# A mixture-of-experts stage written out by whole experts, with 16 KB of contiguous weights a partition

### What does this kernel compute?

```python
D_MODEL, SEQ, N_GROUPS, EXPERTS_PER_GROUP, N_EXPERTS, TOP_K, D_EXPERT = 1024, 256, 4, 4, 16, 2, 512

def hierarchical_moe(h, w_rg, b_rg, w_re, b_re, w_e_gate, w_e_up, w_e_down):
    ...   # grp, expert and gate of each token; its rows in blocks of one expert
    def expert_block(args):
        xb, e = args
        u = jax.nn.silu(xb @ w_e_gate[e]) * (xb @ w_e_up[e])
        return u @ w_e_down[e]
    y_rows = lax.map(expert_block, (x_rows, block_e)).reshape(R, D)
    y = jax.ops.segment_sum(y_rows.astype(jnp.float32) * row_gate[:, None], row_tok, num_segments=N + 1)[:N]
```

### What was edited?

A round becomes a whole expert: four chunks of gate and up (512 inner columns) of the next expert, four transposes, and two chunks of the down product. The loops over rounds are written out. For gate and up, partition p now holds rows 8p to 8p+7 of the matrix instead of rows p, p+128, ..., so that its 8 KB in a chunk are contiguous in memory (two transfers of 4 KB a partition); the gathered tokens are laid out to match by reading `y` with a stride of eight elements. VectorE takes 1536 of the 2048 columns of the low split in this stage. The down product has one pair of PSUM banks instead of two, and a window's scatter is done in two parts, one for each tile of tokens, between the chunks of the round after.

```diff
+EXPERTS = 16
+LO_V_MOE = 1536
+def gate_up_chunk(e, c):
+    return START["moe"] + (c if e == 0 else 6 * e - 2 + c)
+def down_chunk(e, i):
+    return START["moe"] + (6 * e + 8 + i if e < EXPERTS - 1 else 6 * EXPERTS - 2 + i)
+def lo_split(n):
+    return LO_V_MOE if START["moe"] <= n < START["moe"] + 6 * EXPERTS else LO_V
...
+        def expert_gate_up(e, c):
+            w = (a["w_expert_gate"], a["w_expert_up"])[c // 2][0][e].rearrange("(p k) c -> p (k c)", k=KD)
+            at = CHUNK * (c % 2)
+            return [(slice(1024 * i, 1024 * i + 1024), w[:, at + 1024 * i:at + 1024 * i + 1024].unsqueeze(1), 1)
+                    for i in range(2)]
+        def expert_down(e, i):
+            return full_rows(a["w_expert_down"][0][e], 2 * i)
...
 # TensorE
+                def scatter(w, t):
+                    bank = 6 if t == 0 or w < WINDOWS - 1 else 2
+                    if t == 0:
+                        pe.wait_ge(slot_y_lo, w + 1)
+                    elif bank == 6:
+                        pe.wait_ge(scatter_taken, NT * w + 1)
+                    for half in range(2):
+                        for part in slot_y:
+                            last = pe.matmul(psum[:, bank + half, :], pickT[:, w, t, :], part[:, 512 * half:512 * half + 512],
+                                             start=part is slot_y[0], stop=part is slot_y[1])
+                    last.then_inc(scattered, 1)
+                def turn_hidden(e):
+                    pe.wait_ge(hid_done, NT * (e + 1))
+                    for f in range(4):
+                        last = pe.transpose(psum[:, 2 * (e % 2), f * P:f * P + P], expert_hid[:, e % 2, f * P:f * P + P], ident)
+                    last.then_inc(hid_turned, 1)
+                def step(e):
+                    w = e // 4 - 1
+                    gate_up_chunk_of(e + 1, 0)
+                    gate_up_chunk_of(e + 1, 1)
+                    if e == 6:
                         gather(2, (0, 1))
+                    turn_hidden(e)
+                    if e % 4 == 0 and e:
+                        scatter(w, 0)
+                    gate_up_chunk_of(e + 1, 2)
+                    gate_up_chunk_of(e + 1, 3)
+                    if e % 4 == 0 and e:
+                        scatter(w, 1)
+                    if e == 6:
                         gather(2, (2, 3))
+                    down_sum(e)
...
-                    with pe.Fori(0, 3) as it:
-                        step(w, 8 * w, it)
-                        step(w, 8 * w + 1, it)
...
+                for e in range(EXPERTS - 1):
+                    step(e)
+                turn_hidden(EXPERTS - 1)
+                down_sum(EXPERTS - 1)
+                scatter(WINDOWS - 1, 0)
+                scatter(WINDOWS - 1, 1)
...
 # ScalarE
+                def gated(e):
+                    act.wait_ge(weights_used, gate_up_chunk(e, 1) + 1)
+                    act.activation(expert_silu[:, e % 2, :], psum[:, 2 * (e % 2), :], ACT.Silu,
+                                   scale=slotv[:, e // 4, 16:17]).then_inc(silu_done, NT)
...
-                act.activation(y_hi, y[:, :, :], ACT.Copy).then_inc(gained_hi, 1)
+                act.activation(y_hi.rearrange("p t (k q) -> p t k q", k=KD), y.rearrange("p t (q k) -> p t k q", k=KD),
+                               ACT.Copy).then_inc(gained_hi, 1)
...
 # VectorE, and GpSimd with slice(lo_split(n) ..., CHUNK)
-                dve.tensor_tensor(w_lo[:, n % SPLIT, 0:LO_V], raw[:, n % RAW, 0:LO_V],
-                                  w_hi[:, n % SPLIT, 0:LO_V].bitcast(F32), ALU.subtract).then_inc(lo_v_done, 1)
+                c = slice(0, lo_split(n) if it is None else LO_V)
+                dve.tensor_tensor(w_lo[:, n % SPLIT, c], raw[:, n % RAW, c], w_hi[:, n % SPLIT, c].bitcast(F32),
+                                  ALU.subtract).then_inc(lo_v_done, 1)
...
+                def hidden(e):
+                    dve.wait_ge(silu_done, NT * (e + 1))
+                    dve.wait_ge(weights_used, gate_up_chunk(e, 3) + 1)
+                    dve.scalar_tensor_tensor(expert_hid[:, e % 2, :], psum[:, 2 * (e % 2) + 1, :], slotv[:, e // 4, e:e + 1],
+                                             expert_silu[:, e % 2, :], ALU.mult, ALU.mult).then_inc(hid_done, NT)
...
+                def step(e):
+                    n, w = gate_up_chunk(e + 1, 0), e // 4 - 1
+                    if e % 4 == 0 and e:
+                        take_slot_y(w)
+                    split_through(n + 3)
...
+                    split_through(n + 4)
+                    take_hidden(e)
+                    if e % 4 == 0 and e:
+                        take_scatter(w, 0)
+                    split_through(n + 5)
+                    hidden(e + 1)
+                    if e % 4 == 0 and e:
+                        take_scatter(w, 1)
...
+                    split_through(n + 8)
```

More of the change, by code:

```diff
@@ L43 @@
 FF_GROUPS = 2816 // GROUP
-MOE_GROUPS = 16 * 512 // GROUP
+EXPERTS = 16
+LO_V_MOE = 1536
 WINDOWS = 4
@@ L50 @@
 PHASES = [("mix_in", 12), ("mem_kv", 4), ("mix_out", 4), ("cross_q", 2), ("cross_out", 2),
-          ("moe", 3 * MOE_GROUPS), ("ffn1_0", 3 * FF_GROUPS), ("diff_in", 12), ("diff_out", 4),
+          ("moe", 6 * EXPERTS), ("ffn1_0", 3 * FF_GROUPS), ("diff_in", 12), ("diff_out", 4),
           ("ffn2_0", 3 * FF_GROUPS), ("ffn1_1", 3 * FF_GROUPS), ("na_in", 12), ("na_out", 4),
@@ L275, in two_blocks @@
         over_y = region(2048, 1024)
+        expert_silu, expert_hid = (z.rearrange("p r t f -> p r (t f)") for z in (silu, hid))
+        expert_h_hi, expert_h_lo = (z[:, :, :, :].rearrange("p r f s -> p r (f s)").rearrange("p r (f s) -> p r f s", f=4)
+                                    for z in (h_hi, h_lo))
         over_silu, over_hidT, over_hid = fb[:, 0:512], fb[:, 512:1024], fb[:, 1024:1536]
@@ L365, in two_blocks @@
                    "diff_out": (a["diff_w_out_2"][0], 4), "na_out": (a["na_w_out_2"][0], 4)}
-        FFN = {"moe": MOE_GROUPS, "ffn1_0": FF_GROUPS, "ffn2_0": FF_GROUPS, "ffn1_1": FF_GROUPS,
+        FFN = {"moe": EXPERTS, "ffn1_0": FF_GROUPS, "ffn2_0": FF_GROUPS, "ffn1_1": FF_GROUPS,
                "ffn2_1": FF_GROUPS}
@@ L381, in gate_up @@
             for i, w in enumerate(swiglu_weights(name)[:2]):
[L382 to L389, removed]
+                src = w.rearrange("(k p) c -> p k c", p=P)[:, k0:k0 + 4, :]
+                c = bass.ds(it * (2 * GROUP) + g * GROUP, GROUP) if it is not None else slice(g * GROUP, g * GROUP + GROUP)
+                parts.append((i, src[:, :, c], 4))
             return parts
@@ L395, in down @@
             for i in (1, 0):
[L396 to L402, removed]
-            return parts
+                r = bass.ds(it * (2 * GROUP) + g * GROUP + P * i, P) if it is not None else slice(g * GROUP + P * i, g * GROUP + P * i + P)
+                parts.append((slice(1024 * i, 1024 * i + 1024), w[r, :].unsqueeze(1), 1))
+            return parts
+        def expert_gate_up(e, c):
[5 more added lines that the diff above has]
+            return full_rows(a["w_expert_down"][0][e], 2 * i)
         def shifted(value, it, per):
@@ L415, in gather_bank @@
         def gather_bank(w, q):
-            return q if w == 0 else 2 + q % 2
+            return q if w == 0 else 6 + q % 2
         def gathered_views(w, q):
@@ L467, in swiglu, with experts @@
                 load(n + 3 * groups - 1, down(name, groups - 1, None))
+            def experts():
+                for c in range(4):
+                    load(gate_up_chunk(0, c), expert_gate_up(0, c))
+                for e in range(EXPERTS):
+                    if e + 1 < EXPERTS:
+                        for c in range(4):
+                            load(gate_up_chunk(e + 1, c), expert_gate_up(e + 1, c))
+                    for i in range(2):
+                        load(down_chunk(e, i), expert_down(e, i))
             sp.dma_start(x[:, 0, :], a["x"][0, 0:P, :]).then_inc(x_landed[0], 16)
@@ L490, in _ @@
             out_projection("cross_out")
-            swiglu("moe")
+            experts()
             swiglu("ffn1_0")
@@ L660, in experts @@
             def experts():
-                base = START["moe"]
                 def gather(w, quarters):
@@ L671, in gather @@
                         elif q < 2:
-                            pe.wait_ge(scatter_taken, 1)
+                            pe.wait_ge(scatter_taken, NT)
                         else:
@@ L699, in gate_up_half, with gate_up_chunk_of @@
+                def gate_up_chunk_of(e, c):
+                    n, (xh, xl) = gate_up_chunk(e, c), window_x[e // 4]
+                    weights(n)
+                    if c == 0 and e % 8 == 0:
+                        pe.wait_ge(gathered_lo, 4 * (e // 8) + 4)
                     for k in range(4):
[L700 to L703, removed]
+                        w = slice(512 * k, 512 * k + 512)
+                        f = 4 * (c % 2) + k
```

(186 more changed lines are left out.)

2 lines of the change are left out of this document (removed).

### Where does the old version spend its time?

One profiled execution on the slowest core, in us unless ns is written; L12 is line 12 of the kernel. 1 busy time (PEld: TensorE's weight loads), 2 busy tenths in 40 slices (PEclk: granted clock), 3 DMA queues, 4 the chain that ended last, 5 costly groups with the idle time before them and its releaser, 6 DMA issues.

```text
span 1757.9 us, 21690 instructions
## 1 busy us (share of the span) xinstructions
PE 1652.6 (94%) x7491; PEld 1313.7 (75%) x7511; DVE 886.5 (50%) x1111; ACT 792.5 (45%) x870; POOL 943.9 (54%) x431
## 2 busy tenths in 40 slices
PE   7889997899999989999998999999999999999997
PEld 5666775677777758887876688877888787768886
DVE  4543355777777753335377433354333654343333
ACT  4522333577766644433543444344444433244433
POOL 4235432699899945554625455545555440145553
PEclk9985997999999989999999999999999995799999
DMA  9430442599999955555530665555655550045550
GB/s 326 148 110 10 132 136 84 190 339 344 305 344 333 343 170 177 186 191 167 192 120 5 230 200 187 191 167 177 193 180 191 170 193 21 13 163 173 190 167 24
DMA packets 218845, 315.60 MB, mean 180 GB/s; under 512 B 14352, under 2 KB 170784, under 8 KB 218656
## 3 DMA queue, kind: packets, MB, share of 16 engines
q1 hardware_dynamic: 212832, 301.21, 51.6%
q10 hardware_dynamic: 5952, 13.59, 2.2%
HBM read 313.71 MB, written 1.05 MB: 179 GB/s over the span
## 4 chain that ended last, share of the span: by engine, by line
PE 74%; POOL 11%; issue 6%; DVE 6%; ACT 2%; DMA 0%; POOLq 0%; DVEq 0%; ACTq 0%
PE psum L511 16%; PE psum L513 15%; PE psum L512 15%; POOL sb_w_lo L2103 11%; PE psum L633 4%; PE psum L634 4%; PE psum L635 4%; PE psum L855 3%; PE psum L888 3%; PE psum L871 2%; PE psum L533 2%; PE psum L617 1%; ACT sb_w_hi L1121 1%; PE psum L527 1%; PE psum L859 1%
## 5 line engine op out<-in xcount | busy, mean ns | idle before, releaser
L2103 POOL TENSOR_TENSOR sb_w_lo<-sb_raw,sb_w_hi 128x768 fp32r<-128x768 f32 x284 | 864.1, 3056 | 612.9 <-ACT sb_w_hi L1121 612.9
L1457 DVE TENSOR_TENSOR sb_w_lo<-sb_raw,sb_w_hi 128x1280 fp32r<-128x1280 f32 x284 | 492.3, 1734 | 430.1 <-ACT sb_w_hi L1121 429.9
L1121 ACT ACTIVATE sb_w_hi<-sb_raw 128x2048 fp32r<-128x2048 f32 x284 | 542.1, 1912 | 245.3 <-PE psum L635 113.9
L511 PE MATMUL psum<-sb_w_hi,sb_x_hi 128*128 128x512 f32 x1344 | 540.0, 402 | 18.2 <-DVE sb_x_lo L1479 12.9
L513 PE MATMUL psum<-sb_w_hi,sb_x_lo 128*128 128x512 f32 x1344 | 526.4, 392 | 0.0
L512 PE MATMUL psum<-sb_w_lo,sb_x_hi 128*128 128x512 f32 x1344 | 526.1, 391 | 0.0
L511 PEld LDWEIGHTS psum<-sb_w_hi,sb_x_hi 128*128 128x128 f32 x1344 | 254.3, 189 | 83.7 <-DVE sb_x_lo L1479 17.8
L513 PEld LDWEIGHTS psum<-sb_w_hi,sb_x_lo 128*128 128x128 f32 x1344 | 253.6, 189 | 54.6
L512 PEld LDWEIGHTS psum<-sb_w_lo,sb_x_hi 128*128 128x128 f32 x1344 | 254.4, 189 | 50.0
L633 PE MATMUL psum<-sb_w_hi,sb_h_hi 128*128 128x512 f32 x352 | 137.3, 390 | 6.0 <-DVE sb_h_lo L1665 6.0
L634 PE MATMUL psum<-sb_w_lo,sb_h_hi 128*128 128x512 f32 x352 | 137.0, 389 | 0.0
(11 more groups left out here) (268 smaller groups left out, 1525.2 us busy)
## 6 DMA issues: line engine op xcount, KB each, us to landing
sb_raw<-ffn_wg SPq DMA_DIRECT2D x88, 512.0 KB, 4.0
sb_raw<-ffn_wu SPq DMA_DIRECT2D x88, 512.0 KB, 5.0
sb_raw<-ffn_wd SPq DMA_DIRECT2D x88, 512.0 KB, 4.1
sb_raw<-w_expert_gate SPq DMA_DIRECT2D x64, 512.0 KB, 3.8
sb_raw<-w_expert_up SPq DMA_DIRECT2D x64, 512.0 KB, 4.9
sb_raw<-w_expert_down SPq DMA_DIRECT2D x64, 512.0 KB, 4.3
sb_raw<-w_in SPq DMA_DIRECT2D x24, 512.0 KB, 10.7
sb_raw<-diff_w_in SPq DMA_DIRECT2D x24, 512.0 KB, 4.6
```

What stands on the lines that cost most here:

```text
L511: pe.matmul(bank, xh, wh, start=first, stop=False)
L1121: act.activation(w_hi[:, n % SPLIT, :], raw[:, n % RAW, :], ACT.Copy).then_inc(hi_done, 1)
L1457: dve.tensor_tensor(w_lo[:, n % SPLIT, 0:LO_V], raw[:, n % RAW, 0:LO_V], w_hi[:, n % SPLIT, 0:LO_V].bitcast(F32), ALU.subtract).then_inc(l ...
L2103: pool.tensor_tensor(w_lo[:, n % SPLIT, LO_V:CHUNK], raw[:, n % RAW, LO_V:CHUNK], w_hi[:, n % SPLIT, LO_V:CHUNK].bitcast(F32), ALU.subtrac ...
```

### What were the times without the change?

| | |
|---|---|
| median of 3 runs | 1764.77 us (1760.92 to 1765.74) |
| profiled execution, span | 1757.9 us |
| TensorE matmul busy | 1652.6 us (94%), 7491 instructions |
| VectorE busy | 886.5 us (50%) |
| ScalarE busy | 792.5 us (45%) |
| GpSimd busy | 943.9 us (54%) |
| DMA | 315.60 MB, mean 180 GB/s, 218845 packets, of them 170784 under 2 KB |

### Did it help?

New time over old: 0.9888, so faster.

| | before | after |
|---|---|---|
| median | 1765.26 us (1760.92 to 1765.90, 4 runs) | 1744.79 us (1743.11 to 1746.69, 4 runs) |
| profiled execution, span | 1757.9 us | 1740.4 us |
| first gate product of the experts | 307.41 us | 305.55 us |
| last down product of the experts starts | 619.34 us | 601.73 us |
| first product with the second token tile in the next dense stage | 640.62 us | 621.51 us |

The ratio is 0.9888, with a 95% interval of 0.9874 to 0.9902: 20.5 us faster. The forecast was 1757 us, 8 us faster, in a range of 1749 to 1766 us.

The account below looks back on a forecast made before the run. GpSimd's low split was taken to bound the expert stage, then TensorE: 193 us in place of 200 for 64 chunks, 10 us over 96, less 2 us taken back; 1764.8 - 8 = 1757 us, 1749 to 1766 in 8 cases of 10.

Parts of the forecast that it names:

- GpSimd paces the stage: Expert stage, 400 to 600 us: GpSimd's low split, 3066 ns for 768 columns, sets the pace of 3.12 us a chunk.
- TensorE becomes the next limit: Expert stage after the change: TensorE limits, with 193 us in place of 200 for 64 chunks.
- The sum over the stage, 10 us less 2: Expert stage, 96 chunks: 10 us saved by the TensorE pace, 2 us taken back, 8 us faster.
- TensorE's work: 64 expert chunks: 768 products, 43 transposes, 16 scatter matmuls at 0.229 us, 189 us, plus 32 gather matmuls, about 4 us.
- The 2 us taken back: Expert stage: window sum copies, strided reads of y and the wider last hidden exchange return 2 us of the gain.
- The copies of the window sums: Ahead of the split in the expert stage: hold ScalarE and VectorE about 1 us each, three times.
- The last hidden exchange: Copy and split of the last expert's transposed hidden values: wider, perhaps 1 us together with the strided reads of y.
- GpSimd at 2.04 us for 512 columns: Low split in the expert stage: GpSimd should need about 2.04 us a chunk with 512 columns.
- VectorE at 2.36 us for 1536 columns: Low split in the expert stage: 1967 x 1.2 = 2.36 us, 2.6 us a chunk with the larger hidden operations.
- the bound: Expert weight transfers: must carry 1.049 MB in about 3.0 us, 350 GB/s; should pass, as the kernel's start shows 365.
- the rival: Expert weight transfers: pieces 16 KB apart land slower, say 3.2 us a chunk, stage 7 us longer, 1772 us; slower 0.11.
- The strided reads of y: Token layout for the expert stage: perhaps 1 us together with the wider last hidden exchange.

### Why the direction of the prediction was right and its size wrong

**The main cause, stated outright.** In the expert stage GpSimd's part of the low split set the pace, at 3.06 us a chunk. Moving 256 of its 768 columns to VectorE is the whole gain. That one edit on the kernel before gave 1742.8 us, 19.9 us below the kernel before on that chip; the full change gave 1744.8 us, 20.5 us below it. The full change without that edit gave 1767.1 us, slower than before by 0.26% (0.09 to 0.42%). Whole-expert rounds, written-out loops, contiguous weights and the scatter in two parts together brought nothing to the time of the kernel.

**GpSimd paces the stage: right.** The prediction read this from 8.4 us of idle time in 200. The chain of waits of the kernel before has GpSimd's split on 90% of 480 to 530 us, that of the kernel after only TensorE.

**TensorE becomes the next limit: right.** With GpSimd cut further, to 256 columns, an expert took 16.81 us in place of 16.91 us.

**The sum over the stage, 10 us less 2: the step that failed.** The prediction set 193 us for 64 chunks against 200 us. Counted from the 29th to the 93rd chunk by the starts of VectorE's low split, they took 201.8 us before and 189.4 us after: 12.4 us saved in place of 7. Two terms were mis-sized.

The first is TensorE's work. It was priced at 0.229 us for every 512-column product, scatter matmul and transpose alike, the mean of a dense stage, and 193 us in all. It took 189.4 us between the two chunks, which is 3.6 of the 5.4 us that were missing. The products are not what was off: 766 recorded ones took 175.0 us, 0.228 us each. The transposes were. Four of them, 128 columns wide, hold TensorE up by 0.44 us, as the starts behind them show:

```profile
492.46 0.60 PE L738 MATMUL psum<-sb_const,sb_fb 128*128 128x128 f32 x4
492.81 0.48 PE L538 MATMUL psum<-sb_w_hi,sb_x_hi 128*128 128x512 f32 x1
493.13 0.39 PE L539 MATMUL psum<-sb_w_lo,sb_x_hi 128*128 128x512 f32 x1
```

From the first to the third row are 0.67 us, of which one product has its 0.23. So 44 transposes took 4.8 us where 0.229 us each makes 10. The rest is 24 scatter matmuls at 5.8 us, where 16 had been counted, and 32 gather matmuls at 3.8 us.
The second is the pace before. It was taken as 200 us for the 64 rows that lay in a window of 200 us; by starts it was 201.8 us, the other 1.8 us.

The 2 us taken back were too few rather than too many, and for another reason than was given. The copies of the window sums, put at about 1 us each on ScalarE and VectorE, cost next to nothing: TensorE was idle for 0.1 us from 340 to 590 us, where all three lie. The last hidden exchange, 512 columns wide, cost 2.3 us more by itself, and the seven matmuls at half clock behind it 1.4 us. By the 96th chunk the kernel was 22.0 us ahead and by the last down product 17.6 us. Another 3.4 us came from ahead of the stage and from the hand-over behind it, which the prediction did not count; the clock differs there between the two executions.

**GpSimd at 2.04 us for 512 columns: wrong, without harm.** The prediction scaled its time by its columns. It measured 2.75 us. That this still lies under TensorE's 2.82 us a chunk, by 3%, is luck. The timeline shows an isolated pair, with both engines' parts of one chunk released together and nothing else on either, before:

```profile
288.73 1.49 DVE L1457 TENSOR_TENSOR sb_w_lo<-sb_raw,sb_w_hi 128x1280 fp32r<-128x1280 f32 x1 [3.38 <-ACT sb_w_hi L1121]
288.77 3.12 POOL L2103 TENSOR_TENSOR sb_w_lo<-sb_raw,sb_w_hi 128x768 fp32r<-128x768 f32 x1 [0.89 <-ACT sb_w_hi L1121]
```

and after:

```profile
286.04 1.76 DVE L1483 TENSOR_TENSOR sb_w_lo<-sb_raw,sb_w_hi 128x1536 fp32r<-128x1536 f32 x1 [3.38 <-ACT sb_w_hi L1152]
286.09 2.85 POOL L2122 TENSOR_TENSOR sb_w_lo<-sb_raw,sb_w_hi 128x512 fp32r<-128x512 f32 x1 [0.89 <-ACT sb_w_hi L1152]
```

Where VectorE's split does not overlap it, GpSimd's 768 columns take 1.81 us and its 512 columns 1.28 us:

```profile
315.37 1.81 POOL L2103 TENSOR_TENSOR sb_w_lo<-sb_raw,sb_w_hi 128x768 fp32r<-128x768 f32 x1 [23.48 <-ACT sb_w_hi L1121]
313.54 1.28 POOL L2122 TENSOR_TENSOR sb_w_lo<-sb_raw,sb_w_hi 128x512 fp32r<-128x512 f32 x1 [24.60 <-ACT sb_w_hi L1152]
```

So GpSimd's span beside VectorE is nearly VectorE's time plus its own: 1.49 + 1.81 = 3.30 us against 3.12, and 1.76 + 1.28 = 3.04 us against 2.85. With 1792 and 256 columns the same pair shows 2.02 + 0.74 = 2.76 us against 2.57. In the steady part of the stage GpSimd's mean is lower than these sums, by 0.24, 0.29 and 0.38 us (3.06, 2.75 and 2.38 us). What a column moved to VectorE saves is the difference of the two engines' rates, not GpSimd's rate: 256 columns cost VectorE 0.27 us and save GpSimd 0.53 us, and the span of the isolated pair shrank by 0.27 us. The Trainium skill, page "SBUF — State Buffer", section "Who interferes with whom", says that a VectorE instruction with two SBUF inputs contends with a GpSimd instruction that reads SBUF, as an exclusive lock that whoever issues first holds. Both splits read two SBUF tensors, VectorE's starts 0.04 to 0.05 us ahead in the pairs above, and the spans of these pairs agree to within 0.2 us.

**VectorE at 2.36 us for 1536 columns: too high.** It measured 1.89 us. Its 1.97 us for 1280 columns was already longer than the 1.49 us of the isolated split, and scaling by columns multiplied that excess.

**The transfers: the bound held, the rival fell.** The strongest way to end slower was that transfers at a busy share of 1.00 and 339 GB/s were at their limit, or would land slower with rows 16 KB apart. The kernel after moved 374 GB/s from 340 to 400 us, the kernel before with the new split alone 367 GB/s with pieces of 1 KB, and with the rows of before put back (pieces of 2 KB) the kernel after took 1744.5 us in place of 1744.8 us.

**The strided reads of y: priced too low.** The high copy of y took 4.02 us in place of 1.89 us and the low one 3.89 us in place of 2.29 us. Only the second is in front of the gather: from the ranking matmuls to the gather it is 5.75 us in place of 4.32 us, 1.4 us more, where "perhaps 1 us" was allowed for this and the last hidden exchange together, which cost 2.3 us more.

### What carries over to other kernels?

Price a stage that will become bound by TensorE from start-to-start distances of each kind of matmul, not from a mean over another stage, and take the old pace between two starts, not from a row count in a window. Where VectorE and GpSimd share one elementwise job on SBUF operands, start from the sum of their times alone instead of scaling the time of one; here the slower one's measured time lay 0.2 to 0.4 us below that sum, and the share to look for is the one that brings it just under the next engine's pace. A busy share of 1.00 on the DMA engines with landings of 4 to 5 us and a queue that waits for free buffers (162 us of the expert stage here, by the waits of the queue) is demand, and says nothing of the limit.

### What did the runs show of the hardware?

- The DMA engines' busy share was 1.01 at 344 GB/s, 0.99 at 374 and 1.07 at 367, all from 340 to 400 us of the expert stage: a share near 1 was not a ceiling.
- Four transposes of 128 columns between products held TensorE up by 0.44 us, 0.11 us each; a product of 512 columns took 0.228 us.
- A read of y with a stride of eight float32 elements doubled ScalarE's copy of 128 x 2048 (1.89 to 4.02 us) and lengthened VectorE's subtraction by 1.6 us.
- TensorE's granted clock in one untouched attention stage stayed at 0.50 or at 1.00 with TensorE busy all the time in both, worth 28 to 33 us of 1745. A change of the split elsewhere in the kernel went with the second in four runs of four, by their mean clocks; what decides it was not tested.
